# Expert gate and up products with the tokens' high and low parts side by side

## The diff under test

The high and low part of the tokens now lie side by side in one tile, so one 512-column matmul with the high weights makes both of their products, the one in each half of a bank; the low weights' product with the high tokens is added to the first half. Gate has one bank and up the other, instead of one bank with both for each of two blocks. The two halves have to be added afterwards: ScalarE copies the second half to SBUF and VectorE adds the first, once for gate and once for up. The silu reads the gate sum, and the multiply the up sum. TensorE waits for gate's sum ahead of the next gate product, and for up's sum ahead of the next up product.

```diff
@@ -2032,17 +2032,18 @@
         guh, gul = ([p.sb(f"{n}{f}", [P, 2, KD, P], F32R) for f in range(RING)] for n in ("guh", "gul"))
         wdh, wdl = ([p.sb(f"{n}{f}", [P, D], F32R) for f in range(2)] for n in ("wdh", "wdl"))
         xe = p.sb("xe", [P, TH, D])
-        xh, xl = ([p.sb(f"{n}{b}", [P, KD, CAP], F32R) for b in range(2)] for n in ("xh", "xl"))
+        xhl = [p.sb(f"xhl{b}", [P, KD, 2, CAP], F32R) for b in range(2)]
+        gl, gsum, ul, us = (p.sb(n, [P, CAP]) for n in ("gl", "gsum", "ul", "us"))
         gs, hid = p.pair("gs", [P, CAP]), p.pair("hid", [P, CAP])
         hh, hl = p.pair("hh", [P, CAP], F32R), p.pair("hl", [P, CAP], F32R)
         ye = [p.sb(f"ye{h}", [P, D]) for h in range(TH)]
         now = [p.sb(f"now{b}", [P, TH], U32) for b in range(2)]
-        pg = [p.ps(f"pg{b}", [P, 2, CAP]) for b in range(2)]
+        pg = [p.ps(f"pg{q}", [P, 2, CAP]) for q in range(2)]
         pt = [p.ps(f"pt{b}", [P, 2, CAP]) for b in range(2)]
         py = [p.ps(f"py{n}", [P, HALF]) for n in range(2 * TH)]
         gu_in, wd_in = p.pair_of_sems("gu_in"), p.pair_of_sems("wd_in")
         xe_in = p.sem("xe_in")
-        names = ("turned", "xh_ready", "xl_ready", "guh_ready", "gul_ready", "wdh_ready", "wdl_ready", "gu_done", "gs_ready",
+        names = ("turned", "xh_ready", "xl_ready", "guh_ready", "gul_ready", "wdh_ready", "wdl_ready", "gate_done", "gu_done", "gl_ready", "gsum_ready", "ul_ready", "us_ready", "gs_ready",
                  "hid_ready", "hh_ready", "hl_ready", "f_done", "ye_act", "ye_dve", "added", "ye_sent", "now_ready",
                  "hot_ready", "listed", "got_taken", "listing", "idx_ready")
         m = {n: p.sem(n) for n in names}
@@ -2161,13 +2162,13 @@
                 for f in range(FT + 1):
                     if f < FT:
                         pe.wait_ge(m["gul_ready"], 4 + e * FT + f + 1)
-                        pe.wait_ge(m["hid_ready"], e * FT + f + 1)
                         for q in range(2):
+                            pe.wait_ge(m["us_ready" if q else "gsum_ready"], e * FT + f + 1)
                             for c in range(KD):
-                                for n, (w, x) in enumerate(((guh, xh), (guh, xl), (gul, xh))):
-                                    mm = pe.matmul(pg[f % 2][:, q, :], w[f % RING][:, q, c, :], x[b][:, c, :],
-                                                   start=(c == 0 and n == 0), stop=(c == KD - 1 and n == 2))
-                        mm.then_inc(m["gu_done"], 1)
+                                pe.matmul(pg[q][:], guh[f % RING][:, q, c, :], xhl[b][:, c], start=(c == 0), stop=False)
+                                mm = pe.matmul(pg[q][:, 0, :], gul[f % RING][:, q, c, :], xhl[b][:, c, 0, :],
+                                               start=False, stop=(c == KD - 1))
+                            mm.then_inc(m["gu_done" if q else "gate_done"], 1)
                     if f == FT - TURNS and not last:
 
                         pe.wait_ge(m["got_taken"], e + 1 if has_list(e) else EXPERTS - ls.READY)
@@ -2200,7 +2201,7 @@
 
             def high_x(e, b, c):
                 act.wait_ge(m["turned"], e * TURNS + c + 1)
-                act.activation(xh[b][:, 2 * c:2 * c + 2, :], pt[c % 2][:], ACT.Copy).then_inc(m["xh_ready"], 1)
+                act.activation(xhl[b][:, 2 * c:2 * c + 2, 0, :], pt[c % 2][:], ACT.Copy).then_inc(m["xh_ready"], 1)
 
             high_gu(0, 0)
             for c in range(TURNS):
@@ -2210,9 +2211,13 @@
 
             def body(e, b, last):
                 for f in range(FT):
+                    act.wait_ge(m["gate_done"], e * FT + f + 1)
+                    act.activation(gl[:], pg[0][:, 1, :], ACT.Copy).then_inc(m["gl_ready"], 1)
+                    act.wait_ge(m["gsum_ready"], 1 + e * FT + f + 1)
+                    act.wait_ge(m["hid_ready"], e * FT + f + 1)
+                    act.activation(gs[f % 2][:], gsum[:], ACT.Silu).then_inc(m["gs_ready"], 1)
                     act.wait_ge(m["gu_done"], RING + e * FT + f + 1)
-                    act.wait_ge(m["hid_ready"], e * FT + f + 1)
-                    act.activation(gs[f % 2][:], pg[f % 2][:, 0, :], ACT.Silu).then_inc(m["gs_ready"], 1)
+                    act.activation(ul[:], pg[1][:, 1, :], ACT.Copy).then_inc(m["ul_ready"], 1)
                     act.wait_ge(m["hid_ready"], 2 + e * FT + f + 1)
                     act.wait_ge(m["f_done"], e * FT + f + 1)
                     act.activation(hh[f % 2][:], hid[f % 2][:], ACT.Copy).then_inc(m["hh_ready"], 1)
@@ -2234,6 +2239,8 @@
         def _(dve):
             dve.sem_inc(m["xl_ready"], 2)
             dve.sem_inc(m["hid_ready"], 2)
+            dve.sem_inc(m["gsum_ready"], 1)
+            dve.sem_inc(m["us_ready"], 1)
             dve.sem_inc(m["ye_dve"], 2)
             dve.sem_inc(m["idx_ready"], 1)
             dve.sem_inc(m["gul_ready"], 4)
@@ -2253,7 +2260,7 @@
 
             def low_x(e, b, c):
                 dve.wait_ge(m["xh_ready"], e * TURNS + c + 1)
-                dve.tensor_tensor(xl[b][:, 2 * c:2 * c + 2, :], pt[c % 2][:], xh[b][:, 2 * c:2 * c + 2, :].bitcast(F32),
+                dve.tensor_tensor(xhl[b][:, 2 * c:2 * c + 2, 1, :], pt[c % 2][:], xhl[b][:, 2 * c:2 * c + 2, 0, :].bitcast(F32),
                                   ALU.subtract).then_inc(m["xl_ready"], 1)
 
             low_gu(0, 0)
@@ -2264,8 +2271,13 @@
 
             def body(e, b, last):
                 for f in range(FT):
+                    dve.wait_ge(m["gl_ready"], e * FT + f + 1)
+                    dve.tensor_tensor(gsum[:], pg[0][:, 0, :], gl[:], ALU.add).then_inc(m["gsum_ready"], 1)
+                    dve.wait_ge(m["ul_ready"], e * FT + f + 1)
+                    dve.tensor_tensor(us[:], pg[1][:, 0, :], ul[:], ALU.add).then_inc(m["us_ready"], 1)
+                    dve.wait_ge(m["us_ready"], 1 + e * FT + f + 1)
                     dve.wait_ge(m["gs_ready"], e * FT + f + 1)
-                    dve.tensor_tensor(hid[f % 2][:], gs[f % 2][:], pg[f % 2][:, 1, :], ALU.mult).then_inc(m["hid_ready"], 1)
+                    dve.tensor_tensor(hid[f % 2][:], gs[f % 2][:], us[:], ALU.mult).then_inc(m["hid_ready"], 1)
                     dve.wait_ge(m["hh_ready"], e * FT + f + 1)
                     dve.tensor_tensor(hl[f % 2][:], hid[f % 2][:], hh[f % 2][:].bitcast(F32), ALU.subtract).then_inc(m["hl_ready"], 1)
                     if f + 2 < FT or not last:
```

## The program it belongs to

```python
def expert_choice_ffn(h, w_router, b_router, w_gate, w_up, w_down):
    B, S, _ = h.shape
    C = CAPACITY_FACTOR * S // N_EXPERTS
    ...
    gval, idx = lax.top_k(jnp.swapaxes(aff, 1, 2), C)
    bidx = jnp.arange(B)[:, None, None]
    xe = h[bidx, idx]
    hid = jax.nn.silu(jnp.einsum('becd,edf->becf', xe, w_gate)) * jnp.einsum('becd,edf->becf', xe, w_up)
    ye = jnp.einsum('becf,efd->becd', hid, w_down) * gval[..., None].astype(h.dtype)
    return jnp.zeros_like(h).at[bidx, idx].add(ye)
```

## The kernel as it stood

| what | value |
|---|---|
| median of three runs | 3246.96 us (3245.14 to 3247.04) |
| span of the profiled execution | 3245.3 us |
| TensorE busy | 2738.5 us, 84% |
| VectorE busy | 1588.8 us, 49% |
| ScalarE busy | 1079.2 us, 33% |
| TensorE busy, 2200 to 2400 us | 198.88 of 200 us, granted clock 1.00 |
| VectorE and ScalarE busy, 2200 to 2400 us | 115.14 and 92.04 of 200 us |
| the gate and up products' share of the chain that ended last | 23% |
| idle time of TensorE at those products, waiting for the tokens' low part | 7.1 us in 16 waits |

### Profiler output for the unedited kernel

One profiled execution on the slowest core, in us unless ns is written; L12 is line 12 of the kernel. 1 busy time (PEld: TensorE's weight loads), 2 busy tenths in 40 slices (PEclk: granted clock), 3 DMA queues, 4 the chain that ended last, 5 costly groups with the idle time before them and its releaser, 6 DMA issues. The chain is left out here.

```text
span 3245.3 us, 49671 instructions
## 1 busy us (share of the span) xinstructions
PE 2738.5 (84%) x17359; PEld 2421.9 (75%) x17359; DVE 1588.8 (49%) x2897; ACT 1079.2 (33%) x2004; POOL 391.3 (12%) x485
## 2 busy tenths in 40 slices
PE   3999999679955465589897993499999999999997
PEld 2788899656645455378776883399999999999997
DVE  5541110144468766322365555565555556555553
ACT  5220011134433244211233330144444444444443
POOL 2000000010035455100101220000000000000010
PEclk7999999889976767799998995699999999999999
DMA  3112221142235455132100222166666667666663
GB/s 131 58 55 68 75 73 48 32 151 69 69 97 159 147 164 163 49 127 90 39 1 27 84 84 97 64 209 204 202 208 203 207 200 229 199 208 198 206 211 88
DMA packets 294290, 404.83 MB, mean 125 GB/s; under 512 B 26496, under 2 KB 230144, under 8 KB 294144
## 3 DMA queue, kind: packets, MB, share of 16 engines
q1 hardware_dynamic: 284928, 369.14, 34.9%
q0 software_dynamic: 9216, 33.56, 4.1%
HBM read 324.85 MB, written 77.80 MB: 124 GB/s over the span
## 5 line engine op out<-in xcount | busy, mean ns | idle before, releaser
L2168 PE MATMUL moe_pg<-moe_xh,moe_guh 128*128 128x256 f32 x2048 | 582.6, 284 | 7.1 <-DVE moe_xl L2256 7.1
L2168 PE MATMUL moe_pg<-moe_xh,moe_gul 128*128 128x256 f32 x2048 | 580.1, 283 | 0.0
L2168 PE MATMUL moe_pg<-moe_xl,moe_guh 128*128 128x256 f32 x2048 | 580.1, 283 | 0.0
L2168 PEld LDWEIGHTS moe_pg<-moe_xh,moe_guh 128*128 128x128 f32 x2048 | 393.3, 192 | 17.0 <-issue 12.5
L2168 PEld LDWEIGHTS moe_pg<-moe_xl,moe_guh 128*128 128x128 f32 x2048 | 393.5, 192 | 3.2
L2168 PEld LDWEIGHTS moe_pg<-moe_xh,moe_gul 128*128 128x128 f32 x2048 | 393.3, 192 | 0.0
L2245 DVE TENSOR_TENSOR moe_gul<-lists_gu,moe_guh 128x2048 fp32r<-128x2048 f32 x128 | 293.5, 2293 | 178.3 <-ACT moe_guh L2193 178.3
L2193 ACT ACTIVATE moe_guh<-lists_gu 128x2048 fp32r<-128x2048 f32 x128 | 243.2, 1900 | 107.0 <-PEq L2126 107.0
L2155 PE MATMUL moe_py<-moe_wdh,moe_hh 128*128 128x512 f32 x512 | 205.9, 402 | 0.0
L2215 ACT ACTIVATE moe_gs<-moe_pg 128x256 f32<-128x256 f32 x128 | 49.2, 384 | 465.7 <-PE moe_pg L2168 465.6
L2155 PE MATMUL moe_py<-moe_wdl,moe_hh 128*128 128x512 f32 x512 | 200.0, 391 | 0.0
(11 more groups left out here) (361 smaller groups left out, 5942.2 us busy)
## 6 DMA issues: line engine op xcount, KB each, us to landing
lists_gu<-in_w_exp_gate SPq DMA_DIRECT2D x64, 1024.0 KB, 5.4
lists_gu<-in_w_exp_up SPq DMA_DIRECT2D x64, 1024.0 KB, 8.5
lists_wd<-in_w_exp_down SPq DMA_DIRECT2D x64, 1024.0 KB, 5.0
normed_w<-in_w_in SPq DMA_DIRECT2D x11, 1024.0 KB, 6.3
ml_pre<-scratch_mqk SPq DMA_DIRECT2D x16, 520.0 KB, 5.7
norm_x<-in_x SPq DMA_DIRECT2D x16, 512.0 KB, 6.0
scratch_mqk<-proj_flat SPq DMA_DIRECT2D x32, 256.0 KB, 3.0
scratch_wide<-proj_wide SPq DMA_DIRECT2D x64, 128.0 KB, 1.7
```

Of the source, the lines that this page charges most:

```text
L2168: mm = pe.matmul(pg[f % 2][:, q, :], w[f % RING][:, q, c, :], x[b][:, c, :], start=(c == 0 and n == 0), stop=(c == KD - 1 and n == 2))
```

## Measured

New time over old: 1.0114, so slower.

| what | before | after |
|---|---|---|
| median | 3247.0 us (3245.14 to 3247.29) | 3282.73 us (3281.23 to 3285.71), four runs each |
| ratio to before | | 1.0114, 95% interval 1.010 to 1.0128 |
| span of the profiled execution | 3245.3 us | 3279.6 us |
| TensorE, VectorE, ScalarE busy | 2738.5, 1588.8, 1079.2 us | 2775.9, 1688.0, 1179.8 us |
| first list matmul ahead of the expert stage, to the end | 2066.7 to 3245.3: 1178.6 us | 2059.6 to 3279.6: 1220.0 us |

The ratio is not quite that of the two medians, which is 1.0110. The expert stage grew by 41.4 us. The stages ahead of it, whose code is the same, ended 7.1 us earlier in this execution; why stays open (the kernel before itself spread from 3238.68 to 3246.62 us in 14 later runs).

The account below looks back on a forecast made before the run. The ring of ScalarE and VectorE was expected to replace TensorE as the bound: 3247 + 12 (14 experts) - 2 (last two, without one-hots) + 9 (ScalarE's lateness passed on) = 3266 us, range 3248 to 3283.

Parts of the forecast that it names:

- TensorE saves 21 to 22 us: Expert stage, gate and up products: sixteen triples (5.76 us a block) become sixteen pairs (5.60), 21 to 22 us less over 128 blocks.
- The ring becomes the bound, 8.65 us: Expert blocks with one-hots: four short steps lengthen the ScalarE-VectorE ring from 7.45 to about 8.65 us, above TensorE's 8.35.
- 72.2 us for an expert, +12 us in all: One expert's blocks at the ring's pace: 72.2 us instead of 71.3, +0.9 for each of 14 experts, 12 us.
- ScalarE comes 1.3 us late at the loop's turn, and the ring passes it on, +9 us: An expert's first silu: a ring without slack passes its lateness on, 1.3 to 2.5 us in some seven experts, 9 us.
- The other side, 3232 us by short steps that overlap better: Expert stage: TensorE stays the bound, losing only 0.45 us per expert at the low part; about 3232 us; chance of faster 0.09.

## Afterwards

### Why the prediction was wrong in its size

**The main cause, outright.** The kernel became 36 us slower because the ring of VectorE and ScalarE (the steps that the two hand each other, one behind another from a block to the next) became longer than TensorE's share of a block, 8.68 us against 8.38, and this cost twice. First, the ring held each of the 14 experts with one-hots to about 73.0 us instead of 71.3: some 23 us. With the one-hots moved by one step on VectorE, the ring unchanged and the clock dips gone, the kernel took 3266.1 us, 22 more than the kernel before. Second, the ring's lateness brought VectorE's last one-hot (a mask from which TensorE sums a later expert's token list) only when TensorE already waited for it; the 32 short list matmuls behind it went from 0.96 to 2.49 us, and in 11 of the 14 experts TensorE's granted clock then fell to 0.50 for 3.4 us. Each such expert took 74.6 us instead of 73.0, so some 18 us in all (18.8 by the clock rows). (Together that is the 41 us by which the expert stage grew; the stages ahead of it, with unchanged code, happened to end 7 us earlier in the profiled execution.) The slow list matmuls by themselves cost next to nothing, since the ring holds the expert anyway: 73.0 us with them and without a dip, 72.9 with quicker ones. The kernel before with only its last one-hots made later took 3292.1 us, 48 more, with the same two signs: list matmuls of 2.6 us, and the clock at 0.50 behind 13 of 14 of them. With the one-hots put into VectorE's idle gap, and all new work kept, the changed kernel took 3233.2 us, 10.5 less than the kernel before.

**TensorE saves 21 to 22 us.** Mis-sized. The starts of one block's gate and up products span 5.52 us (32 matmuls) against 5.63 (48), and with the copies and sums left out, blocks that only TensorE paces took 8.38 us against 8.50. That is 0.12 us in each of 128 blocks, 15 us. The prediction took the spacing of a 512-column product from a run of such products (0.23) and subtracted two rounded figures, 5.76 and 5.60; 128 times their difference is in fact 20.5 us.

**The ring becomes the bound, 8.65 us.** Right, within 0.04 us: forecast 8.65, 8.65, 8.85, 8.6 and 8.25, measured 8.69, 8.67, 8.87, 8.60 and 8.29 where the clock stayed at 1.00 (the expert from 2389.12 us). Durations from rows, added in the engines' program order, gave it.

**72.2 us for an expert, +12 us in all.** Mis-sized. Experts without a dip took 73.0 us. The ring was counted as the pace of every block, at 8.25 us in the last ones. But TensorE's share of a block in which it also transposes the next tokens is not 8.35 us but 8.83 (8.95 before), so the ring caught up with it, and TensorE paced the last of these blocks itself: 8.83 us where 8.25 was written, and 8.44 in the one ahead of it. The rest is 0.04 us at most in each block. Here the bound changed hands within an expert, and the expert took longer than either the ring's sum of 72.2 us or the 70.7 us that TensorE needed where it was the bound. Measured: +1.7 us an expert, not +0.9.

**ScalarE comes 1.3 us late at the loop's turn, and the ring passes it on, +9 us.** This step failed in mechanism. What was read as lateness is a table load ahead of the silu, before and after the change:

```profile
2382.47 1.28 ACT L2215 ACT_TABLE_LOAD   x1 [5.09 <-PE moe_pg L2168]
2383.76 0.38 ACT L2215 ACTIVATE moe_gs<-moe_pg 128x256 f32<-128x256 f32 x1
```

```profile
2383.84 1.28 ACT L2215 ACT_TABLE_LOAD   x1
2386.35 0.39 ACT L2215 ACTIVATE moe_gl<-moe_pg 128x256 f32<-128x256 f32 x1 [1.22 <-PE moe_pg L2169]
2386.75 1.28 ACT L2218 ACT_TABLE_LOAD   x1
2388.05 0.42 ACT L2218 ACTIVATE moe_gs<-moe_gsum 128x256 f32<-128x256 f32 x1
2389.12 0.39 ACT L2220 ACTIVATE moe_ul<-moe_pg 128x256 f32<-128x256 f32 x1 [0.66 <-PE moe_pg L2169]
```

In the kernel before (first rows) the load begins when the block's products end, and the silu is late by it. In the changed kernel (second rows) there are two loads, but the silu now needs gate's sum alone and runs while up's products are still being made; both loads lie in that time, and the copy behind them still waits 0.66 us for TensorE. Apart from the three without a clock dip, experts with and without the loads took the same 74.5 to 74.7 us. The term is 0. The Trainium skill, page "ScalarE: Activation LUTs", section "What ACT_TABLE_LOAD costs", gives about 1283 ns for the load; the rows agree with 1.28 us. It counts about 1380 ns of drain on top for every switch to another set; here the silu started 1.31 us after the end of the copy ahead of its load, so these rows show none.

**What no step foresaw: the list matmuls and the clock.** The prediction put them at nothing, and counted waits by their lengths alone; this is the other step that failed in mechanism. VectorE finished the one-hots at 2487.75 us and TensorE's last down product had begun at 2487.54, so by length about 0.1 us was lost; yet what followed, slow list matmuls and then the slow clock, cost about 18 us in all. The 9 us of the table loads stood by chance where a part of this should have been, so the forecast of 3266 us missed by 17 and not by 26.

**The other side, 3232 us by short steps that overlap better.** It did not come about; its single term, 0.45 us more for each expert at the tokens' low part, did (13.9 us of waits instead of 7.1). With the one-hots in VectorE's idle gap, where TensorE is the bound again, the kernel did come to such a time, 3233.2 us; its expert stage was 8 us shorter than before (1170.3 against 1178.6), which is 15 us saved less 7 of added waits.

### What to carry to other kernels

Before work is moved from a busy engine to two idle-looking ones, add up the ring between them in program order, block by block; 49% busy says nothing where the steps stand one behind another. If the ring is near the bound, first move independent work into the gap where one of the two waits for the other: here that one move turned a loss of 1.1% into a gain of 0.35%. And look for runs of very short matmuls behind a semaphore: a wait that ends just in time can cost several times its length there, and only the granted clock shows the second half of it.

### What the runs showed of the hardware

32 pairs of a weight load and a 5-column matmul took 0.82 us from their first start to the next product when the last one-hot ahead of them had been ready 2.1 to 3.3 us earlier (26 ns a pair), 1.32 to 1.44 us with 1.1 to 1.2 us of lead (41 to 45 ns), and 2.32 to 2.38 us with 0.16 us (about 74 ns). The granted clock was 1.00 in the first two, and for the third in the three experts without a dip, whose lists are as slow. That TensorE's instructions are prepared ahead of their turn, and that a pair costs about 74 ns where nothing is prepared, is only argued from these three points; the profile has no row for it. The Trainium skill, page "TensorE: Matmul & The Clock Gate", section "What happens when you issue a matmul", gives about 62 ns for a MATMUL that the sequencer decodes itself, and the section "Wait — 56ns, not 53.3ns?" a floor of about 25 ns from start to start; the 26 ns agree with the floor, and the 74 ns, for a load and a matmul together, lie above the first figure.

In the 14 experts with one-hots the clock fell only behind, or in the last 0.4 us of, list matmuls of 2.46 to 2.65 us: 11 of 14 times in the changed kernel, 13 of 14 in the kernel before with late one-hots, never with lists of 0.96 or 1.46 to 1.58 us. Why three experts (and one) escaped with the same slow list is open, and so is whether it is the slow list or the wait ahead of it that lowers the clock, as every slow list had both. A dip cost 1.6 us: experts with one took 74.6 us and those without 73.0.
